# Another bank for the last first-layer modulation turns, four banks for the query units, and one set of four modulation units in down1

### What is the reference?

```python
mods = jnp.einsum('bd,lde->lbe', jax.nn.silu(c), ada_w) + ada_b[:, None, :]
for i in range(DEPTH):
    sh_m, sc_m, g_m, sh_f, sc_f, g_f = jnp.split(mods[i][:, None, :].astype(x.dtype), 6, axis=-1)
    h = rms_norm(x, norm_w[i, 0]) * (1 + sc_m) + sh_m
    if i % 2 == 0:
        y = ab_mixer(h, ...)   # SSD heads beside sliding-window attention: z, xbc, dt, q, k, v = split(h @ w_in)
    else:
        y = cd_mixer(h, ...)   # gated DeltaNet heads beside block attention, also one projection and one output product
    x = x + g_m * rms_norm(y, norm_w[i, 1])
    h = rms_norm(x, norm_w[i, 2]) * (1 + sc_f) + sh_f
    y = conv_ffn(h, ...)       # gelu(gate) * val after h @ w_up and a causal convolution, then @ w_down
    x = x + g_f * rms_norm(y, norm_w[i, 3])
```

### Which lines change?

The turns of the last two quads (modulation units 44 to 51) go to `AB[0]` in place of `PB[2]`, and TensorE's wait for their reading moves from the fourth up-projection unit of layer 0 to the start of down0. The units of q0 and q1 take the four `PB` banks in turn, not two, and two waits for q1's copies stand before the matmuls that use `PB[2]` and `PB[3]` there. The modulation units 92 to 95, summed beside down1, form one group of four (two terms of 512 columns beside each of four units) in place of two groups of two (four terms of 256 columns). In `post_norm` the small sum `y_part` stands ahead of the first scaling.

```diff
-ADA_GROUPS = [range(m, m + 4) for m in range(52, 72, 4)] + [range(m, m + 2) for m in range(72, ADA_UNITS, 2)]
+ADA_GROUPS = [range(m, m + 4) for m in range(52, 72, 4)] + [range(m, m + 2) for m in range(72, 92, 2)] + [range(92, ADA_UNITS)]
...
-            return n % 4 if name[:-1] in ("dt", "conv", "up") else n % 2
+            return n % 4 if name[:-1] in ("dt", "conv", "q", "up") else n % 2
...
-                     ("k1", 1): 74, ("k1", 3): 76, ("v1", 1): 78, ("down1", 3): 92, ("down1", 4): 94}
+                     ("k1", 1): 74, ("k1", 3): 76, ("v1", 1): 78, ("down1", 4): 92}
...
-                mm((PB[2] if i > 10 else PB[3])[:, ada_column(i):ada_column(i) + 4], ada_rows[:, i % 2], ...).then_inc(ada_added, 4)
+                mm((AB[0] if i > 10 else PB[3])[:, ada_column(i):ada_column(i) + 4], ada_rows[:, i % 2], ...).then_inc(ada_added, 4)
 
             def ada_sums(m, bank):
 
                 p = ada_group(m)
+                if m == 72:
+                    pe.wait_ge(copied, freed[PARTS["q1"][0] + 1][1])
                 pe.wait_ge(ada_terms, 8 * p + 8)
...
                     n = n0 + j
-                    if name == "up0" and isinstance(k, int) and k == 3:
-                        pe.wait_ge(mods_read, 4)
                     if before[n] is not None:
...
             def decay_sums():
 
+                pe.wait_ge(copied, freed[PARTS["q1"][0]][1])
                 pe.wait_ge(gate_ready, 2)
...
             project("up0", done=2)
+            pe.wait_ge(mods_read, 4)
             accumulate(1, range(FT))
...
-                        if name == "down0":
+                        if name in ("down0", "down1"):
                             m, t = ADA_WITH[name] + j // 4 * 4, 2 * (j % 4)
                             ada_term(m, t, i)
                             halves.pop(0)()
                             ada_term(m, t + 1, i)
                             for half in halves:
                                 half()
+                            if name == "down1" and k == 3:
+                                read_mods(92, 96, PB[2])
+                                make_gain(1, 3, 8)
                             return
...
-                        read_mods(44, 52, PB[2])
+                        read_mods(44, 52, AB[0])
                         make_gain(0, 3, 4)
-                    if name == "down1" and isinstance(k, int) and k == 3:
-                        read_mods(92, 96, PB[2])
-                        make_gain(1, 3, 8)
...
                     dve.wait_ge(y_sqd, 4 * post + 2 * b + 1)
+                    dve.tensor_scalar(M("y_part", b, 1), M("y_ms", b, 1), EPS_COL, None, ALU.add).then_inc(y_part, 1)
                     scaled(0, b)
-                    dve.tensor_scalar(M("y_part", b, 1), M("y_ms", b, 1), EPS_COL, None, ALU.add).then_inc(y_part, 1)
                     dve.wait_ge(y_sqd, 4 * post + 2 * b + 2)
```

More of the change, by code:

```diff
@@ L641, in ada_turn @@
                 pe.wait_ge(ada_copied, 13 if i > 10 else i + 1)
-                mm((PB[2] if i > 10 else PB[3])[:, ada_column(i):ada_column(i) + 4], ada_rows[:, i % 2], cst[:, CST["ident"]:CST["ident"] + P:32]).then_inc(ada_added, 4)
+                mm((AB[0] if i > 10 else PB[3])[:, ada_column(i):ada_column(i) + 4], ada_rows[:, i % 2], cst[:, CST["ident"]:CST["ident"] + P:32]).then_inc(ada_added, 4)
             def ada_sums(m, bank):
                 p = ada_group(m)
+                if m == 72:
+                    pe.wait_ge(copied, freed[PARTS["q1"][0] + 1][1])
                 pe.wait_ge(ada_terms, 8 * p + 8)
```

### Where does the old version spend its time?

How to read it: one execution, slowest core, us unless ns; L and a number is a source line. 1 busy time by engine, 2 the same in 40 slices (tenths; PEclk the granted TensorE clock), 3 DMA queues, 4 the chain that set the end, 5 groups by cost and what they waited for, 6 DMA issues and landing times.

```text
span 1000.1 us, 24483 instructions
## 1 busy us (share of the span) xinstructions
PE 957.5 (96%) x8601; PEld 883.9 (88%) x8601; DVE 774.1 (77%) x1641; ACT 609.7 (61%) x1364; POOL 19.3 (2%) x20
## 2 busy tenths in 40 slices
PE   5899999989999999999999989999999999999997
PEld 4899988867999999887999989889897699999786
DVE  1688646687788888978888888876779988888855
ACT  2666656675766666446666676764564576666444
POOL 0000000000000000000000000113000000000000
PEclk9999999999999999999999999999999999999999
DMA  9857683638755666883576654233126846666663
GB/s 351 313 172 237 228 333 144 221 138 303 281 180 176 182 187 181 302 319 125 171 249 223 199 176 159 65 107 98 53 100 249 302 146 178 184 188 175 183 189 127
DMA packets 56467, 197.38 MB, mean 197 GB/s; under 512 B 6275, under 2 KB 8483, under 8 KB 56268
## 3 DMA queue, kind: packets, MB, share of 16 engines
q1 hardware_dynamic: 56396, 196.41, 59.3%
HBM read 195.30 MB, written 1.09 MB: 196 GB/s over the span
## 4 chain that ended last, share of the span: by engine, by line
PE 73%; DVE 14%; DMA 4%; ACT 4%; issue 2%; SPq 2%; DVEq 0%; ACTq 0%
PE proj L614 56%; PE acc L614 16%; DVE w_lo L1821 5%; DVE ada_sum L1836 2%; DMA ada_long<-in_ada_stream 2%; DVE ada_pairs L1836 2%; DMA ada_ssd<-in_ada_stream 1%; DMA raw<-in_w_stream 1%; SPq L475 1%; ACT w_hi L1332 1%; SPq L513 1%; DVE scores L2066 1%; PE acc L883 1%; DVE conv L1897 0%; ACT scores L1503 0%
## 5 line engine op out<-in xcount | busy, mean ns | idle before, releaser
L1821 DVE TENSOR_TENSOR w_lo<-raw,w_hi 128x512 fp32r<-128x512 f32 x522 | 354.5, 686 | 64.4 <-ACT w_hi L1332 62.7
L614 PE MATMUL proj<-h_hi,w_hi 128*128 128x256 f32 x1384 | 394.0, 285 | 4.1 <-DVE conv L1897 1.4
L1332 ACT ACTIVATE w_hi<-raw 128x512 fp32r<-128x512 f32 x522 | 322.9, 625 | 122.1 <-PE acc L614 95.8
L614 PE MATMUL proj<-h_hi,w_lo 128*128 128x256 f32 x1384 | 391.5, 283 | 0.0
L614 PE MATMUL proj<-h_lo,w_hi 128*128 128x256 f32 x1384 | 391.5, 283 | 0.0
L614 PEld LDWEIGHTS proj<-h_hi,w_hi 128*128 128x128 f32 x1384 | 265.4, 192 | 6.0 <-DVE conv L1897 1.8
L614 PEld LDWEIGHTS proj<-h_lo,w_hi 128*128 128x128 f32 x1384 | 265.5, 192 | 0.3
L614 PEld LDWEIGHTS proj<-h_hi,w_lo 128*128 128x128 f32 x1384 | 265.4, 192 | 0.0
L614 PE MATMUL acc<-w_hi,a_hi 128*128 128x512 f32 x304 | 122.4, 403 | 3.6 <-DVE w_lo L1821 3.5
L614 PE MATMUL acc<-w_lo,a_hi 128*128 128x512 f32 x304 | 118.9, 391 | 0.0
L614 PE MATMUL acc<-w_hi,a_lo 128*128 128x512 f32 x304 | 118.8, 391 | 0.0
(11 more groups left out here) (336 smaller groups left out, 1162.3 us busy)
## 6 DMA issues: line engine op xcount, KB each, us to landing
raw<-in_w_stream SPq DMA_DIRECT2D x264, 512.0 KB, 3.6
ada_long<-in_ada_stream SPq DMA_DIRECT2D x40, 512.0 KB, 6.9
ada_first<-in_ada_stream SPq DMA_DIRECT2D x24, 512.0 KB, 5.0
ada_out<-in_ada_stream SPq DMA_DIRECT2D x12, 512.0 KB, 4.6
ada_mid<-in_ada_stream SPq DMA_DIRECT2D x8, 512.0 KB, 6.7
ada_ssd<-in_ada_stream SPq DMA_DIRECT2D x8, 512.0 KB, 5.0
ada_ssd<-in_ada_stream SPq DMA_DIRECT2D x8, 256.0 KB, 12.7
bias<-bias_scratch SPq DMA_DIRECT2D x2, 1024.0 KB, 6.3
```

The lines of the kernel that those rows point to most:

```text
L614: return pe.matmul(out, a, b, start=start, stop=stop, skip_group_check=True)
L1332: act.activation(hi, src, ACT.Copy).then_inc(w_rounded, 1)
L1821: dve.tensor_tensor(lo, src, hi.bitcast(F32), ALU.subtract).then_inc(w_split, 1)
```

### What were the times without the change?

| what | value |
|---|---|
| time, median of 3 runs | 1004.77 us (1004.66 to 1006.91) |
| span of the profiled execution | 1000.1 us |
| PE (TensorE matmul) busy | 957.5 us (96%) |
| DVE (VectorE) busy | 774.1 us (77%) |
| ACT (ScalarE) busy | 609.7 us (61%) |
| DMA | 197.38 MB, mean 197 GB/s |
| granted TensorE clock | full in all 40 slices |
| chain that ended last | PE 73%, DVE 14%, DMA 4%, ACT 4%, issue 2%, SPq 2% |

### What was predicted before the run?

The prediction took TensorE, busy for 96% of the span, to bound the kernel. Its terms, 1.0 + 0.7 + 1.4 = 3.1 us, most of which should reach the end, led to 1001.8 us, range 1000.9 to 1003.8.

### Faster or slower?

Run time went down by 0.56%.

| | before | after |
|---|---|---|
| time, median of the 6 runs made beside each other | 1004.88 us | 998.18 us (996.49 to 1000.4) |
| ratio, 95% interval | | 0.9944 [0.9924, 0.9964] |
| the same pair timed again (21 and 10 runs) | 1004.21 us | 998.75 us, ratio 0.9946 [0.9927, 0.9966] |
| span of the profiled execution | 1000.1 us | 996.1 us |

What follows compares the result with a forecast made beforehand.

Steps and rivals of the forecast that it cites:

- three waits: TensorE's waits at layer 0's query units (0.77 us), up-projection start (1.04) and down1 (1.42), counted as 0.7, 1.0 and 1.4.
- The later transfer in down0: Shifted order could land one down0 modulation transfer a 6.9 us slot later on a waiting path: about 1008.5 us; slower 0.07.
- The size of the three terms: Gains counted: 1.0 us at the first up-projection, 0.7 at layer 0's query units, 1.4 at down1.
- the slack that it reckoned with at the fifth unit of the up-projection: VectorE ends that unit's first split half at 277.81; TensorE would ask for it at about 278.2.
- The query units of layer 1 counted as nothing: Layer 1's 0.66 us wait: starting earlier only lengthens the key transposes' 0.33 us wait for ScalarE's silu; 0 counted.
- The terms on VectorE in down1: Sixteen 256-wide terms become eight 512-wide ones of about 0.74 us: 2.2 us less on VectorE, 1.4 counted for TensorE's wait.
- The norms counted as nothing: Moving the tiny sum ahead of the scaling in the norms keeps the same VectorE work in the same stretch: 0.

### Why was the prediction wrong: each TensorE stop was priced by its idle time alone, and the clock was left out?

**The main cause of the gain, as measured.** The change takes out three stops of TensorE: 0.99 us at the query units of layer 0, 1.25 us at the start of layer 0's up-projection, 1.91 us at the start of down1, together 4.15 us. Each of these stages became shorter by that amount in the trace of a kernel with that part of the change alone, and again, within 0.05 us, in both traces of the whole change; the whole change against the kernel before is 4.3 ± 0.4 us at an equal granted clock. Over all runs the time fell by about 5.6 us (means of 62 and 16 runs, 1004.66 and 999.01), and the remaining 1.3 us goes with a higher mean granted clock, 0.9944 against 0.9923.

**Where it acts: right.** The prediction held that TensorE bounds the kernel and that three waits of it could be won. All three went, no new wait took their place in those stages, and the gains reached the end in full: down0, which stands between them and has its own waits for transfers, did not swallow the up-projection's 1.25 us. The later transfer in down0 that could have made the kernel slower did not come: with the up-projection's change alone the end of down0 took 29.87 us, as in one of the two executions of the kernel before (29.87 and 30.93).

**The size of the three terms: wrong, the step that failed first.** The prediction took 0.7 us for the query units, 1.0 for the up-projection and 1.4 for down1, the idle times that the profile lists (0.77, 1.04, 1.42), with a little off. But idle time counts from the end of a matmul, and matmuls overlap: one of 256 columns is listed with 0.28 us here while the next starts after 0.12 us. Across the stop at the up-projection, three starts of which the first and the last lie 0.24 us apart in steady work took 1.54 us, so 1.30 us were lost where the profile lists 1.04 of idle time; at the query units 1.03 where it lists 0.77. The sum should have been about 4.1, not 3.1, which leads to 1000.6 us from the median of 1004.77 that the prediction started from, below its range of 1000.9 to 1003.8. In part for the same reason the slack that it reckoned with at the fifth unit of the up-projection, 0.4 us (278.2 less 277.81), came out at about 0.1. The Trainium skill, page "TensorE: Matmul & The Clock Gate", sections "Single matmul latency" and "Back-to-back issue gap", gives (398 + N) / 2.4 ns for a single bf16 matmul and N / 2.4 + 2.5 ns from start to start, weight loads not counted, both at the full clock; as an estimate for N = 256 that is 273 and 109 ns. The trace comes near with 0.28 us, an end that the profile models, and with 0.12 us between the recorded starts, a tenth more than the estimate.

**The query units of layer 1 counted as nothing: right.** There the bank wait of 0.66 us went too, but the key transposes behind the first unit then waited 1.26 us for ScalarE's silu in place of 0.33, and the stages around it stayed at 103.24 and 20.5 us (103.25 and 20.5 before).

**The terms on VectorE in down1: right in kind.** The prediction had eight wide terms in place of sixteen narrow ones save VectorE 2.2 us, enough for TensorE's wait to go. They took 5.72 us in place of 7.42, so 1.7 less: a wide one took 0.75 us, about as reckoned, but a narrow one 0.48 and the first of each set 0.35, not 0.5. It was enough: they end 0.16 us before TensorE comes to its sums, and the 1.42 us wait goes. By the starts the stop cost 1.58 us; one break for four sums (0.90 us) costs hardly less than two breaks for two sums each without their wait (0.46 and 0.55 us), and the rest of the 1.91 us is about 0.2 of smaller hesitations ahead of it.

**The norms counted as nothing: right.** With the small sum put ahead of the first scaling alone, the time was 1004.29 against 1004.6 us (ratio 0.9994, 0.9979 to 1.0009), and VectorE's stretch in each of the four norms was as long as before within 0.01 us.

**The clock: left out, the step that failed second.** The prediction has no term for the clock; the page of before shows a 9, which is 90% or more, in all slices. The runs show that the clock moves: a run's mean granted clock lies between 0.985 and 0.998, and each us lost to it (one less the mean clock, times the time) costs 0.61 us by a fit of 118 runs. The kernel before stood at 0.9923 over 62 runs, 0.9926 in the last twelve of them, the whole change at 0.9944 over 16. The six runs of it that were measured first had 0.9952 and the later ten 0.9940: that their median is the lower one (998.18 against 998.75 us) is in part luck. The falls lie elsewhere than the stops that went: at the start, in layer 0's attention and SSD, in the scan of layer 1 and in the last few us. The same stall (TensorE busy for about half of 3 us in the attention) is followed by a fall in one execution of the kernel before and not in the other. The difference of the means is about three standard errors; that the change causes it is likely but not shown, and by which stop is open. With the up-projection's change alone, the query units' alone and down1's alone the mean clock was higher too (0.9945, 0.9937, 0.9938), with the norms' alone it was not (0.9923).

The Trainium skill, page "TensorE: Matmul & The Clock Gate", section "What's actually happening", says that the gate has a half and a full level and that the number of matmuls run at the lower one as a kernel warms up differs from run to run. The traces here agree on the two levels and show such a difference in the middle of a kernel: in one execution of the kernel before the clock was at half from 203.2 to 206.6 us, and the end of the SSD, counted from 205.8, took 9.51 us; in the other it was full there, and it took 8.39.

### What carries over to other kernels?

- A stop of TensorE costs what the starts of its matmuls show across it, less their steady spacing; the idle time in the profile leaves out the refill, here 0.26 us at each of two stops with 0.77 and 1.04 us of idle time.
- Before a forecast of less than half a per cent, compare the span of the profiled execution with the times: here the profile showed one of the quicker executions, and the spread of the mean granted clock from run to run (0.985 to 0.998, about 8 us by the fit) moved the time by more than the change did.
- When a wait is taken out, look at the next thing that the same engine asks for: four banks in turn for the query units gave 1 us in layer 0, and in layer 1 the same edit gave nothing, since the next wait ended at the same moment as before.

### What did the runs show of the hardware that was not expected?

- The granted clock falls behind some stalls of TensorE in one execution of a kernel and not in the next, at the same place and with the same busy time ahead of it (1.86 of 3 us ahead of the fall at 203.2 us in the layer 0 SSD, and 1.86 in the execution without it). One fall in layer 1's scan cost its stage about 1.6 us (105.20 and 105.28 us in the two executions with it, 103.65 to 103.68 in the six without).
- One break of TensorE's stream of products for four one-column sums over the partitions cost 0.90 us, nearly as much as two breaks for two such sums each (0.46 and 0.55).
